# Latent attention heads with output and gate on feature partitions, weights divided before their turn, rotary products of both tiles on two halves of the array

### What is the reference?

```python
z_b = split(rms_norm(x) @ w_in[l])[-1]                      # (256, 1024), the gate
q_nope, q_rope = split(rms_norm(c_q) @ w_uq[l])             # 8 heads, 128 + 64
k_nope, v_b = split(rms_norm(c_kv) @ w_ukv[l])              # 8 heads, 128 + 128
s = (q_nope @ k_nope.T + rope(q_rope) @ rope(k_r).T) * 192 ** -0.5   # causal
o_b = (softmax(s) @ v_b) * silu(z_b)
x = x + concat([o_a, o_b]) @ w_out[l]
```

### What was edited?

- The gate `zb` is computed with features on partitions: four half units of 256 columns with four chunks each in place of two row units of 512 columns with eight, copied out by ScalarE (the low part) and VectorE (added, then scaled by each token's factor).
- `divide` on VectorE multiplies a head's exponentials with the reciprocal of their sum in the slot behind the score; before, the reciprocal entered at the output. The turn of the weights waits for that.
- `apply_cols` makes the output with features on partitions, in one product of 256 columns and one of 128 where there were three of 128. VectorE multiplies it with the gate into one of two buffers, and ScalarE and VectorE split it from there: the two transposes of the output are gone.
- The rotary part of the queries is laid out so that token tile 0 lies on partitions 0 to 63 and tile 1 on 64 to 127, with the keys on both; a head's two rotary products use 64 rows each where they used 128 with half of them zero. The two tiles' scores lie in two PSUM banks, in the order nope, nope, rotary, rotary.
- The places in `a` (`TILE`) and in the arena are dealt out anew.

```diff
...
         yield ("kr", l), 2
-        yield from ((("zb", l, i), UC) for i in range(2))
+        yield from ((("zb", l, i), KT // HALF_KC) for i in range(4))
...
             return [tok[:, t, 2048 + UNIT * i:2048 + UNIT * (i + 1)] for t in range(T)]
+        def gate_cols(i):
+            c = 3072 + i % 2 * UNIT
+            return tok[:, i // 2, c:c + UNIT].rearrange("p (f s) -> p f s", f=2)
...
                 pe.matmul(o[:, 1, :], pt_s[:, 2 * P:3 * P], v(1), start=False, stop=True).then_inc(applied, 1)
+            def apply_cols(g, v):
+                pe.wait_ge(p_copied, g + 1)
+                pe.wait_ge(finished, g)
+                o = pa[:, 3, 0:S]
+                pe.matmul(o, v(0), pt_s[:, 0:S], start=True, stop=False, skip_group_check=True)
+                pe.matmul(o[:, P:S], v(1), pt_s[:, S:S + P], start=False, stop=True,
+                          skip_group_check=True).then_inc(applied, 1)
...
                     q, k = qkT[:, h, :], qkT[:, MH + h, :]
-                    for (lo, hi, _), qc, nk in zip(ROWS, (slice(0, P), slice(P, S)), (P, S)):
-                        pe.matmul(pa[:, 0, lo:hi], q[:, qc], k[:, 0:nk], start=True, stop=False)
-                        ins = pe.matmul(pa[:, 0, lo:hi], qrT[:, h // 2, qc], krz[h % 2][:, 0:nk], start=False,
-                                        stop=True)
+                    for t in range(T):
+                        nk = (t + 1) * P
+                        pe.matmul(pa[:, t, 0:nk], q[:, t * P:nk], k[:, 0:nk], start=True, stop=False)
+                    for t in range(T):
+                        r, nk = slice(t * ROPE, (t + 1) * ROPE), (t + 1) * P
+                        ins = pe.matmul(pa[:, t, 0:nk], qrT[r, h, :], krT[r, 0:nk], start=False, stop=True)
...
                     pe.wait_ge(maxed, head_no("diff", l, 7))
-                    for i in range(4):
-                        for t in range(T):
-                            ins = pe.transpose(pa[:, i // 2, i % 2 * S + t * P:i % 2 * S + (t + 1) * P],
-                                               rt[:, t, i * P:(i + 1) * P], ident[:, :])
+                    for h in range(MH):
+                        ins = pe.transpose(pa[:, h // 4, h % 4 * P:(h % 4 + 1) * P],
+                                           rq[:, h, :, :].rearrange("p t c -> p (t c)"), ident[:, :])
...
-                            pe.wait_ge(weighed, 8 * l + h + 1)
+                            pe.wait_ge(weighed, head_no("diff", l, h) + 1)
...
-                            pe.wait_ge(exped, head_no("mla", l, h) + 1)
+                            pe.wait_ge(weighed, head_no("mla", l, h) + 1)
...
                                 pe.wait_ge(moved_lo, head_no("diff", l, 7) + 1)
-                            apply(head_no("mla", l, h), lambda t: tok[:, t, h * MV:(h + 1) * MV])
+                            apply_cols(head_no("mla", l, h), lambda t: tok[:, t, h * MV:(h + 1) * MV])
...
-                    for h, (_, _, _, move_at) in enumerate(MLA_AT):
-                        if slot == move_at:
-                            out_turn(head_no("mla", l, h), mla_ot)
...
                 narrow_unit(("kr", l), X, ROPE, KT // 2, layer_slot)
-                for i in range(2):
-                    row_unit(("zb", l, i), X, lambda j: layer_slot(SLOT["zb"] + UC * i + j))
+                for i in range(4):
+                    half_unit(("zb", l, i), X, lambda j: layer_slot(SLOT["zb"] + KT // HALF_KC * i + j))
...
                         if slot == move_at:
-                            move_hi(g, diff_ot, TILE["diff", l][h])
+                            act.wait_ge(out_turned, DH * l + h + 1)
+                            move_hi(diff_ot, TILE["diff", l][h])
...
-                            move_hi(head_no("mla", l, h), mla_ot, TILE["mla", l][h])
+                            act.wait_ge(finished, head_no("mla", l, h) + 1)
+                            move_hi(mla_og[h % 2], TILE["mla", l][h])
...
                         act.wait_ge(rope_k_turned, l + 1)
-                        act.copy(krz[0][0:ROPE, :], pa[0:ROPE, 0, 0:S])
-                        act.copy(krz[1][ROPE:P, :], pa[ROPE:P, 0, 0:S]).then_inc(rope_k_back, 1)
+                        act.copy(krT, pa[:, 0, 0:S]).then_inc(rope_k_back, 1)
...
-                            ins = act.copy(qrT[:, 2 * b:2 * b + 2, :],
-                                           pa[:, b, :].rearrange("p (a s) -> p a s", a=2))
+                            ins = act.copy(qrT[:, 4 * b:4 * b + 4, :],
+                                           pa[:, b, :].rearrange("p (h s) -> p h s", h=4))
...
-                        act.wait_ge(evac_v, OUT_V["zb", l, 1])
-                        act.wait_ge(evac_a, OUT_A["zb", l, 1])
+                        act.wait_ge(evac_v, OUT_V["zb", l, 3])
...
                 layer_unit(("kr", l), none_out, SLOT["kr"], late=True)
-                for i in range(2):
-                    layer_unit(("zb", l, i), rows_out(tok[:, 0, 3072 + i * UNIT:3072 + (i + 1) * UNIT], r0),
-                               SLOT["zb"] + UC * i)
+                def gate_lows(key):
+                    b = BANKS[key][0]
+                    act.copy(gate_cols(key[2]), ps[:, b:b + 2, S:2 * S]).then_inc(evac_a, 1)
+                for i in range(4):
+                    layer_unit(("zb", l, i), gate_lows, SLOT["zb"] + KT // HALF_KC * i)
...
                         k = 2 * mm + i
-                        ins = dve.tensor_tensor_reduce(scores[:, mm, lo:hi], pa[:, mm, lo:hi],
+                        src = pa[:, i, 0:hi - lo] if apart else pa[:, mm, lo:hi]
+                        ins = dve.tensor_tensor_reduce(scores[:, mm, lo:hi], src,
...
                     s3 = src.rearrange("p (h c) -> p h c", h=heads)
-                    d3 = dst.rearrange("p (h c) -> p h c", h=heads)
-                    rot = rt[:, t, 576:576 + ROPE * heads].rearrange("p (h c) -> p h c", h=heads)
+                    rot = rt[:, t, ROPE:ROPE * (heads + 1)].rearrange("p (h c) -> p h c", h=heads)
...
-                    step(dve.tensor_tensor(d3, s3, bcast(cs), ALU.mult))
-                    return dve.tensor_tensor(d3, d3, rot, ALU.add)
+                    step(dve.tensor_tensor(dst, s3, bcast(cs), ALU.mult))
+                    return dve.tensor_tensor(dst, dst, rot, ALU.add)
...
-                        dve.wait_ge(out_turned, g)
+                        dve.wait_ge(out_turned, DH * l + h)
...
                 def mla_finish(h):
-                    g = head_no("mla", l, h)
-                    dve.wait_ge(applied, g + 1)
-                    dve.wait_ge(out_turned, g)
+                    dve.wait_ge(applied, head_no("mla", l, h) + 1)
                     if h == 0:
+                        dve.wait_ge(out_turned, DH * (l + 1))
                         dve.wait_ge(gate_b, 2 * l + 2)
-                    *_, rec = head_stats(h % 2, 1)
-                    o = pa[:, 3, 0:2 * P].rearrange("p (t v) -> p t v", t=2)
-                    for t in range(T):
-                        gate = tok[:, t, 3072 + h * MV:3072 + (h + 1) * MV]
-                        ins = dve.scalar_tensor_tensor(og[:, t, :], o[:, t, :], rec[:, t:t + 1], gate,
-                                                       ALU.mult, ALU.mult)
-                    ins.then_inc(finished, 1)
+                    dve.tensor_tensor(mla_og[h % 2], pa[:, 3, 0:S], gate_cols(h // 2)[:, h % 2, :],
+                                      ALU.mult).then_inc(finished, 1)
+                def divide(g, e, scores):
+                    reciprocal_step(g, e, 1)
+                    *_, rec = head_stats(e, 1)
+                    for t, (lo, hi, _) in enumerate(ROWS):
+                        w = scores[:, 0, lo:hi]
+                        ins = dve.tensor_scalar(w, w, rec[:, t:t + 1], None, ALU.mult)
+                    ins.then_inc(weighed, 1)
...
                             max_step(g, 0, 2, sc[0], bias[:, h, :], DQK ** -0.5, g - 1)
-                    for h, (_, _, apply_at, _) in enumerate(MLA_AT):
+                    for h, (score_at, _, apply_at, _) in enumerate(MLA_AT):
...
+                        if slot == score_at + 1:
+                            divide(head_no("mla", l, h), h % 2, sc[h % 2])
...
                         for t in range(T):
-                            step(rotate(t, kr[:, t, :], rt[:, t, 512:576], 1))
+                            step(rotate(t, kr[:, t, :], rt[:, t:t + 1, 0:ROPE], 1))
                             for i in range(2):
-                                ins = dve.tensor_copy(krd[:, t, i * ROPE:(i + 1) * ROPE], rt[:, t, 512:576])
+                                ins = dve.tensor_copy(krd[:, t, i * ROPE:(i + 1) * ROPE], rt[:, t, 0:ROPE])
                         ins.then_inc(roped_k, 1)
-                    if slot == KR_AT + 5:
-                        dve.memset(krz[0][ROPE:P, :], 0.0)
-                        dve.memset(krz[1][0:ROPE, :], 0.0)
...
-                        ins = rotate(t, tok[:, t, 2048:2560], rt[:, t, 0:512], MH)
```

(53 more changed lines are left out.)

### What did one profiled run look like?

One profiled execution on the slowest core, in us unless ns is written; L12 is line 12 of the kernel. 1 busy time (PEld: TensorE's weight loads), 2 busy tenths in 40 slices (PEclk: granted clock), 3 DMA queues, 4 the chain that ended last, 5 costly groups with the idle time before them and its releaser, 6 DMA issues.

```text
span 2396.8 us, 31589 instructions
## 1 busy us (share of the span) xinstructions
PE 2379.5 (99%) x12496; PEld 2027.5 (85%) x12496; DVE 1539.9 (64%) x2315; ACT 1160.7 (48%) x1706; POOL 78.4 (3%) x103
## 2 busy tenths in 40 slices
PE   9999999999999999999999999999999999999998
PEld 8888888888888888888888888888888888888886
DVE  6555776655567566555566888765765666666667
ACT  5445564544456554444454545754544444444443
POOL 0000000000000000000000002410000000000000
PEclk9999999999999999999999999999999999999999
DMA  8666554666655456666555666655666666666664
GB/s 293 189 193 183 155 157 135 180 186 193 193 158 150 141 186 184 186 192 193 170 148 151 197 185 188 189 186 174 194 193 192 190 191 190 193 193 185 195 191 141
DMA packets 268943, 436.61 MB, mean 182 GB/s; under 512 B 28371, under 2 KB 82659, under 8 KB 268284
## 3 DMA queue, kind: packets, MB, share of 16 engines
q1 hardware_dynamic: 264096, 420.34, 58.8%
q0 software_dynamic: 2320, 10.94, 1.3%
q10 hardware_dynamic: 2380, 3.32, 0.4%
HBM read 432.40 MB, written 4.24 MB: 182 GB/s over the span
## 4 chain that ended last, share of the span: by engine, by line
PE 96%; DVE 2%; ACT 1%; issue 0%; DMA 0%; POOL 0%; DVEq 0%; ACTq 0%; POOLq 0%
PE ps L568 20%; PE ps L629 17%; PE ps L631 17%; PE ps L633 17%; PE ps L572 10%; PE ps L533 4%; PE ps L537 2%; PE ps L516 1%; PE ps L518 1%; PE ps L517 1%; PE ps L687 1%; PE ps L664 1%; PE ps L1054 1%; DVE w_lo L1672 1%; PE ps L795 0%
## 5 line engine op out<-in xcount | busy, mean ns | idle before, releaser
L1672 DVE TENSOR_TENSOR w_lo<-raw,w_hi 128x1024 fp32r<-128x1024 f32 x795 | 972.9, 1226 | 761.5 <-ACT w_hi L1149 760.5
L1149 ACT CAST w_hi<-raw 128x1024 fp32r<-128x1024 f32 x795 | 831.0, 1048 | 996.7 <-PE ps L633 508.7
L568 PE MATMUL ps<-a,w_hi 128*128 128x512 f32 x2048 | 645.2, 396 | 2.9 <-DVE w_lo L1672 1.4
L629 PE MATMUL ps<-w_hi,a 128*128 128x512 f32 x1816 | 576.8, 399 | 0.0
L631 PE MATMUL ps<-w_lo,a 128*128 128x512 f32 x1816 | 561.0, 390 | 0.0
L633 PE MATMUL ps<-w_hi,a 128*128 128x512 f32 x1816 | 559.9, 389 | 0.0
L572 PEld LDWEIGHTS ps<-a,w_lo 128*128 128x128 f32 x2048 | 384.7, 188 | 90.8
L572 PE MATMUL ps<-a,w_lo 128*128 128x256 f32 x2048 | 402.5, 278 | 0.0
L631 PEld LDWEIGHTS ps<-w_lo,a 128*128 128x128 f32 x1816 | 340.8, 188 | 72.9
L633 PEld LDWEIGHTS ps<-w_hi,a 128*128 128x128 f32 x1816 | 340.8, 188 | 72.9
L629 PEld LDWEIGHTS ps<-w_hi,a 128*128 128x128 f32 x1816 | 332.7, 188 | 65.5 <-issue 4.0
(11 more groups left out here) (269 smaller groups left out, 1587.3 us busy)
## 6 DMA issues: line engine op xcount, KB each, us to landing
raw<-in_w_in SPq DMA_DIRECT2D x383, 512.0 KB
raw<-in_w_out SPq DMA_DIRECT2D x128, 512.0 KB
raw<-in_w_up SPq DMA_DIRECT2D x128, 512.0 KB
raw<-in_w_down SPq DMA_DIRECT2D x128, 512.0 KB
raw<-in_w_ukv SPq DMA_DIRECT2D x32, 256.0 KB
raw<-in_w_uq SPq DMA_DIRECT2D x24, 256.0 KB
arena<-sums_scratch POOLq DMA_DIRECT2D x16, 256.0 KB, 4.3
arena<-in_rows_c POOLq DMA_DIRECT2D x3, 1024.0 KB, 8.2
```

The lines of the kernel that those rows point to most:

```text
L568: pe.matmul(bank(key, f), wh, a[:, tiles[k], :, :].rearrange("p i s -> p (i s)"), start=k == 0, stop=False, skip_group_check=True)
L629: pe.matmul(bank(key, t), a[:, tiles[k], 0, tokens[t]], wh, start=k == 0, stop=False)
L1149: act.copy(w_hi[:, s, 0:size[c]], raw[:, s, 0:size[c]]).then_inc(rounded, 1)
L1672: dve.tensor_tensor(w_lo[:, s, 0:size[c]], raw[:, s, 0:size[c]], w_hi[:, s, 0:size[c]].bitcast(F32), ALU.subtract).then_inc(split, 1)
```

### How long did it take before?

| what | value |
|---|---|
| median of 3 runs | 2397.63 us (2397.57 to 2398.02) |
| the profiled execution: its time, its span | 2398.22 us, 2396.8 us |
| PE busy | 2379.5 us (99%) |
| PE weight load busy | 2027.5 us (85%) |
| DVE busy | 1539.9 us (64%) |
| ACT busy | 1160.7 us (48%) |
| PE on the chain that ended last | 96% |
| DMA, mean over the span | 182 GB/s |

### What was predicted before the run?

TensorE, 99% busy, was taken to bound the kernel. Transposes -3.5, rotary products -2.4 and gate half units +2.2 summed to -3.7 us, so 2393.9 us, range 2391.3 to 2398.5; chances 0.32 faster by over 0.2%, 0.58 within, 0.10 slower.

### What happened to the run time?

Run time stayed within half a per cent, up by 0.15%.

The changed kernel takes 2401.51 us (2400.82 to 2404.37, 20 runs) against 2398.09 us for the kernel before (the median of 20 runs, of which one took 3982.29 us and the others at most 2398.98; the times ahead of the prediction are three of them): a ratio of 1.0015, 95% interval 1.0008 to 1.0021. It is 3.4 us slower, where 3.7 us faster was forecast. The profiled execution took 2401.43 us, its span is 2400.0 us, at the same granted clock (0.999).

A forecast was written before the change was run, and what follows sets the result against it.

The forecast's parts named there:

- the rotary term: Latent heads' scores: the narrow 64-row rotary product hides under the wide one, 0.15 us a head after the row change, -2.4 us.
- the transposes' term: TensorE, latent heads: removing the two transposes of each head's output saves 0.22 us for each of 16 heads, -3.5 us.
- The gate in half units: Gate's weights, both layers: 64 tiles of 512 columns pass through half units at 0.03 us more each, +2.2 us.
- The strongest other way that was named: VectorE, waiting for exponentials and ScalarE's copies, splits weights late; TensorE waits about 0.5 us at 24 places, 2406 us.
- Dividing the weights ahead of their turn: Weights divided a slot early: 2.7 us and more of matmuls should hide the 2 us VectorE needs.

### Why was the prediction wrong?

The main cause of the outcome is that the rotary products on halves of the array cost more than they save, and that VectorE finishes the differential heads late behind the gate's new work. The change was forecast at -3.7 us (2393.9 us, at most 2398.5) and measured at +3.4 us (2401.51 us); the rotary term explains 5.1 us of the difference and the gate 2.2 us, and the transposes' term takes 0.3 us back.

- *The output's two transposes, 0.22 us for each of 16 heads, -3.5 us: held.* With the rotary products back on 128 rows, the stage with the latent heads took 109.0 us in layer 0 (346.84 to 455.83) where the kernel before took 110.87: -1.9 a layer, -3.8 us in all, the transposes and 0.01 us an apply.
- *The rotary products, -2.4 us: this is the step that failed, and by its sign.* The forecast read the differential heads' scores (0.97 us for columns worth 1.30) as an overlap of neighbours that saves 0.33, took 0.22 of it for the narrow rotary product and charged about 0.1 for the change to 64 rows and nothing for the way back. (Its sum has a slip as well: 0.22 less 0.1 is 0.12 a head and not 0.15, -1.9 us and not -2.4; the sign stays.) In fact the two halves run wholly side by side there (the products of a pair start within 0.02 us of each other, at 255.24 and 255.25, so columns worth 1.30 us stream in 0.65), and the rest of the 0.97 us, with the 0.1 us gap ahead of it, is the price of going to 64 rows and back: about 0.4 us. That price is the same for a pair of products as for four, so it cannot be scaled. In a latent head the overlap saves 0.22 us and the two changes cost 0.4: the scores went from 1.32 to 1.49 us, +2.7 us over 16 heads. Put back on 128 rows the kernel took 2398.84 us, 2.7 less; with four changes a head in place of two, and the overlap lost, it took 2411.23 us, 9.7 more, where 0.2 us a change gives 9.8. The Trainium skill, "TensorEngine Tiling (Array Packing)", Key Properties, says "Mode switching requires drain"; this case's traces agree: at both changes of a latent head the weight load starts only with its own product, after 0.33 us idle, and the 64-row product starts 0.31 us after a stream that takes 0.22. That page gives no price for the switch.
- *The gate in half units (256 columns, features on the output's partitions), +2.2 us: the size was off twice.* The gate and the unit behind it lost 4.5 us. The slower stream was put at 0.03 us for each of 64 weight tiles, 2.2 us, and cost about 1.5 us (0.76 a layer). The rest, 2.9 us, are waits that the term left out. Each of the four gate units ends just where VectorE has to finish a differential head, and its work (ScalarE's copy of 0.56 us, then two operations of 0.7 us on VectorE) went ahead of that; TensorE, which turns the head's output one chunk later, waited 10 times instead of twice. With the finish put first the kernel took 2398.27 us, 3.2 less, and of the ten waits the two at the first heads were left, which the kernel before had too.
- *The strongest other way that was named, VectorE late with the weights' low parts, TensorE waiting at 24 places for 0.5 us, 2406 us: the engine was right, the path and the size were not.* In the layers TensorE waited for no weights by more than 0.1 us; it did so only at the program's start (8.8 and 14.1 us), as before the change. VectorE was 65% busy. What came late was one small result with a fixed place in TensorE's stream, at four more places a layer than before.
- *Dividing the weights ahead of their turn costs TensorE nothing: held.* TensorE's turn of the weights (L697) waits nowhere in the kernel after by more than 0.03 us. No run undoes this part alone.

### What carries over to other kernels?

Before putting products on halves of the array, count the changes between full and half rows, not the columns alone: here each change cost 0.2 us, so a pair of small products that saves 0.22 us loses, while a longer run of half-row products between two changes can pay: a differential head's four products take 1.07 us with both changes, by columns one after the other 1.30 us (an estimate; no run put them on 128 rows). When a unit is cut in pieces that end more often, look at what stands behind each end in the order of the engine that empties it: a result that the busiest engine needs soon goes first, the bulk copy second. A share of 65% busy says nothing about this; the list of who waited for whom, before and after, does.

### What did the runs show of the hardware?

- A change between products of 128 and of 64 rows (fp32, 128 columns of weights) took about 0.2 us in either direction: four changes and columns worth 1.30 us took 2.09 us. Around the rotary products the weight load, otherwise hidden, stood idle for 0.33 us and came with its product.
- Products on opposite halves ran side by side in full: the four differential products of a head, columns worth 1.30 us, took 0.97 us and the 0.1 us gap ahead of them, and this holds both changes.
- A wait of TensorE cost its stream more than the idle time that the profile lists: 0.32 us for 0.15 us of it; over its 12 stops of at least 0.05 us for a differential head's finish in the kernel after, 4.8 us for 2.5 us.
